# Dilated sample attention with its own places for rows and keys, and squares on ScalarE, in a two-layer decoder trunk

**Profiler page.** The page is one execution under the profiler, slowest core; times in us unless marked ns, Lnnn a source line. Parts: engine busy times, 40 slices in busy tenths (PEclk is TensorE's granted clock), DMA queues, the critical chain, the costliest instruction groups (busy, mean ns, idle before and its releaser), DMA issues.

```text
span 2394.7 us, 44104 instructions
## 1 busy us (share of the span) xinstructions
PE 2325.5 (97%) x19160; PEld 2285.4 (95%) x19160; DVE 1338.7 (56%) x1310; ACT 885.6 (37%) x729; POOL 164.5 (7%) x179
## 2 busy tenths in 40 slices
PE   7999998999999999999999988989999999999998
PEld 6999997999999999999999976979999999999998
DVE  7578556655445554455655672675554455544554
ACT  6433344433333333333453342543333333333332
POOL 0000212100000000000201023230000000000003
PEclk9999999999999999999999998999999999999999
DMA  6655764455555555555555465545555555555553
GB/s 239 199 189 175 230 204 166 158 177 180 184 178 176 181 181 181 176 179 182 184 167 193 156 203 185 186 162 176 175 178 184 182 175 177 182 184 176 176 181 119
DMA packets 376209, 433.22 MB, mean 181 GB/s; under 512 B 7936, under 2 KB 344144, under 8 KB 375582
## 3 DMA queue, kind: packets, MB, share of 16 engines
q1 hardware_dynamic: 365838, 397.50, 50.6%
q0 software_dynamic: 9552, 33.68, 4.0%
q10 hardware_dynamic: 720, 0.58, 0.1%
HBM read 426.21 MB, written 6.45 MB: 181 GB/s over the span
## 4 chain that ended last, share of the span: by engine, by line
PE 89%; DVE 5%; DMA 3%; ACT 2%; DVEq 1%; issue 0%; POOL 0%; SPq 0%; ACTq 0%
PE acc L724 28%; PE acc L726 28%; PE acc L725 28%; DVE wlo L1200 2%; ACT whi L436 1%; DVE xs L1249 1%; DMA raw<-in_pool_w_out 1%; PE acc L823 1%; DMA xs_flat<-in_cache_win_v 0%; PE acc L802 0%; DMA raw<-in_ffn_w_gate 0%; DMA raw<-in_mem_w_k 0%; DMA raw<-in_dil_w_o 0%; PE acc L803 0%; PE acc L804 0%
## 5 line engine op out<-in xcount | busy, mean ns | idle before, releaser
L1200 DVE TENSOR_TENSOR wlo<-raw,whi 128x2048 fp32r<-128x2048 f32 x372 | 856.2, 2304 | 569.1 <-ACT whi L436 548.0
L724 PE MATMUL acc<-xs,whi 128*128 128x264 f32 (+1 forms) x3776 | 1081.6, 286 | 7.2 <-DVE x L1255 4.5
L726 PE MATMUL acc<-xs,wlo 128*128 128x264 f32 (+1 forms) x3776 | 1073.6, 284 | 0.0
L725 PE MATMUL acc<-xs,whi 128*128 128x264 f32 (+1 forms) x3776 | 1072.8, 284 | 0.0
L436 ACT ACTIVATE whi<-raw 128x2048 fp32r<-128x2048 f32 x372 | 710.6, 1913 | 924.4 <-DMA raw<-in_ffn_w_up 327.8
L724 PEld LDWEIGHTS acc<-xs,whi 128*128 128x128 f32 x3776 | 709.9, 188 | 8.5 <-DVE x L1255 5.2
L726 PEld LDWEIGHTS acc<-xs,wlo 128*128 128x128 f32 x3776 | 713.8, 189 | 0.0
L725 PEld LDWEIGHTS acc<-xs,whi 128*128 128x128 f32 x3776 | 711.4, 188 | 0.2
L724 PE MATMUL acc<-hA,whi 128*128 128x264 f32 (+1 forms) x1216 | 346.9, 285 | 7.1 <-DVE x L1255 2.8
L726 PE MATMUL acc<-hA,wlo 128*128 128x264 f32 (+1 forms) x1216 | 345.7, 284 | 0.0
L725 PE MATMUL acc<-hA,whi 128*128 128x264 f32 (+1 forms) x1216 | 345.0, 284 | 0.0
(11 more groups left out here) (255 smaller groups left out, 1253.3 us busy)
## 6 DMA issues: line engine op xcount, KB each, us to landing
raw<-in_ffn_w_gate SPq DMA_DIRECT2D x88, 1024.0 KB, 5.0
raw<-in_ffn_w_up SPq DMA_DIRECT2D x88, 1024.0 KB, 5.0
raw<-in_ffn_w_down SPq DMA_DIRECT2D x88, 1024.0 KB, 5.3
raw<-in_dil_w_q SPq DMA_DIRECT2D x24, 1024.0 KB, 5.1
raw<-in_pool_w_in SPq DMA_DIRECT2D x16, 1024.0 KB, 5.3
raw<-in_pool_w_out SPq DMA_DIRECT2D x16, 1024.0 KB, 5.4
raw<-in_mem_w_v SPq DMA_DIRECT2D x8, 1024.0 KB, 7.8
raw<-in_mem_w_k SPq DMA_DIRECT2D x8, 1024.0 KB, 5.1
```

The source lines that it names most:

```text
L724: mm(out, w_hi, hi_, start=first, stop=False)
L725: mm(out, w_hi, lo_, start=False, stop=False)
L726: return mm(out, w_lo, hi_, start=False, stop=last)
L1200: v.tensor_tensor(wlo[:, n % NSPLIT, :], raw[:, n % NSPLIT, :], whi[:, n % NSPLIT, :].bitcast(F32), ALU.subtract).then_inc(lo_ready, 1)
```

**Starting point.**

| | before |
|---|---|
| median of 3 runs | 2397.09 us (2396.15 to 2398.17) |
| profiled execution, its time | 2396.78 us |
| its span in the trace | 2394.7 us |
| TensorE busy | 2325.5 us (97%) |
| VectorE / ScalarE / GpSimd busy | 1338.7 / 885.6 / 164.5 us |
| DMA moved | 433.22 MB, mean 181 GB/s |

**Computes.**

```python
def _dilated_mix(h, w_q, w_o, attend):
    n, length, _ = h.shape
    q = (h @ w_q).reshape(n, length, N_DIL_GROUPS, HEADS_PER_GROUP, HEAD_DIM)
    outs, lses = [], []
    for g, (w, d) in enumerate(DIL_PATTERNS):        # (128,1), (512,4), (2048,16)
        o, lse = attend(q[:, :, g], w, d)            # 129 keys for each sample and group
        outs.append(o.astype(jnp.float32))
        lses.append(lse)
    wts = jax.nn.softmax(jnp.stack(lses), axis=0)[..., None]
    o = jnp.sum(wts * jnp.stack(outs), axis=0).astype(h.dtype)
    return o.reshape(n, length, HEADS_PER_GROUP * HEAD_DIM) @ w_o
...
    y = xf * lax.rsqrt(jnp.mean(xf * xf, axis=-1, keepdims=True) + RMS_EPS)   # before each part
...
            x = x + _dilated_mix(h, dil_w_q[j], dil_w_o[j], attend)
            x = x + _mem_attend(_rmsnorm(x, norm_mem_q[l]), mem_k[l], mem_v[l], mem_w_q[l], mem_w_o[l])
            x = x + _swiglu(_rmsnorm(x, norm_ffn[l]), ffn_w_gate[l], ffn_w_up[l], ffn_w_down[l])
```

**Patch.** Each sample's keys and values get a place and a semaphore of their own (in `kx`, `xs_flat`, and the `raw` and `whi` slots of the third and fourth "do" block); turned keys overwrite the rows that they came from. The loads of most rows are issued without waiting for an earlier sample, and the load of the third "do" block waits for the first four samples' values. The last prompt head has a score place of its own, and the order of the stage on each engine is new. For the sums of squares, ScalarE now squares `x` behind each pair of high tiles, and GpSimd only adds.

```diff
-            def squares(done, width=T):
-                for j in range(8):
-                    done(j)
-                    src = x[:, 2 * j:2 * j + 2, 0:width]
-                    gp.tensor_tensor((sq if j else ssq)[:, :, 0:width], src, src, ALU.mult)
-                    eng.drain()
-                    if j:
-                        last = gp.tensor_tensor(ssq[:, :, 0:width], ssq[:, :, 0:width], sq[:, :, 0:width], ALU.add)
...
+            def add_squares(gen):
+                q = SQ0[gen]
+                for j in range(1, 8):
+                    eng.wait_ge(sq_ready, 8 * q + j + 1)
+                    gp.tensor_tensor(ssq[:, :, :], ssq[:, :, :], sq[:, :, :], ALU.add).then_inc(sq_added, 1)
...
+            def squares(gen, j, g):
+                q = SQ0[gen]
+                eng.wait_ge(acc_free, g + 1)
+                if j > 1 or j and q:
+                    eng.wait_ge(sq_added, 7 * q + j - 1)
+                nc.scalar.activation((sq if j else ssq)[:, :, :], x[:, 2 * j:2 * j + 2, :], ACT.Square).then_inc(sq_ready, 1)
...
             def high_tiles(gen, m0, g=None):
                 if g is not None:
...
                     nc.scalar.activation(xs[:, m, 0, :], x[:, m, :], ACT.Copy, scale=gains[:, c:c + 1]).then_inc(xs_high, 1)
+                if g is not None:
+                    squares(gen, m0 // 2, g)
...
             ffn(1)
+            for j in range(8):
+                upto(N0["f1d2"] + 3 * (j // 2) + 4)
+                squares("final", j, G0["f1d2"] + j)
...
-        CACHED += [(("dk", b), (b - 1) % 5 if b else 6) for b in range(TS)]
-        CACHED += [(("dv", b), (b + 7) % 5) for b in range(TS)]
+        CACHED += [(("dk", b), 15 + b) for b in range(TS)]
+        CACHED += [(("dv", b), 15 + TS + b) for b in range(TS)]
...
         def KTb(b):
-            home, at = ((kx, 0), (kx, 1548), (att, 0), (att, 1548))[b % 4]
+            home, at = ((att, 0), (kx, 0), (kx, 1548), (att, 1548))[b] if b < 4 else (xs_flat, (b - 4) * 1548)
             return home[:, at:at + 1548].rearrange("p (k j) -> p k j", k=12)
+        def shared_rows(kind, b):
+            late = (N0["do"] + 2) % NSPLIT, (N0["do"] + 3) % NSPLIT
+            if kind == "dk":
+                if b in (1, 2):
+                    return kx[:, (b - 1) * 1548 + 12:b * 1548]
+                return whi_flat[:, late[0], 0:1536] if b == 3 else xs_flat[:, (b - 4) * 1548 + 12:(b - 3) * 1548]
+            if b < 3:
+                return (raw[:, late[0], 0:1536], whi_flat[:, late[1], 0:1536], raw[:, late[1], 0:1536])[b]
+            return xs_flat[:, 4 * 1548:4 * 1548 + 1536] if b == 3 else KTb(b - 4).rearrange("p k j -> p (k j)")[:, 0:1536]
...
             def load_block(n):
...
+                if n == N0["do"] + 2:
+                    eng.wait_ge(v_used, VU0["dil"] + 4)
...
+        def scores_of(h):
+            return (kx[:, 3096:3864], xs_flat[:, 7744:8128]) if h == NH - 1 else (S[:, 0:768], S[:, 768:1152])
...
             load_cached(eng, ("dk", 0))
+            eng.wait_ge(scored, SC0["m0"] + TS)
+            for b in (1, 2):
+                load_cached(eng, ("dk", b))
...
+            eng.wait_ge(half_used, 2 * (N0["do"] - 1))
+            for key in (("dk", 3), ("dv", 0)):
+                load_cached(eng, key)
             eng.wait_ge(half_used, 2 * N0["do"])
-            for i, (key, _) in enumerate(later):
-                if i >= 5:
-                    kind, b = later[i - 5][0]
-                    if kind == "dk":
-                        eng.wait_ge(turned, TURN0["dk"] + 2 * (b + 1))
-                    else:
-                        eng.wait_ge(v_used, VU0["dil"] + b + 1)
+            for key in [("dk", b) for b in range(4, TS)] + [("dv", b) for b in range(1, 4)]:
                 load_cached(eng, key)
+            eng.wait_ge(scored, SC0["dil"] + 4)
+            for b in range(4, TS):
+                load_cached(eng, ("dv", b))
...
                 dil_turn_keys(0)
                 dil_scores(7)
+                dil_turn_keys(1)
+                dil_turn_keys(2)
                 dil_turn(6)
-                dil_turn_keys(1)
+                dil_turn_keys(3)
                 dil_out(6)
-                dil_turn_keys(2)
+                dil_turn_keys(4)
                 dil_turn(7)
-                dil_turn_keys(3)
+                dil_sample_scores(0)
                 dil_out(7)
-                dil_sample_scores(0)
-                dil_turn_keys(4)
                 dil_turn_keys(5)
+                dil_turn_keys(6)
                 dil_turn_samples(0)
-                dil_turn_keys(6)
                 dil_turn_keys(7)
+                dil_sample_scores(1)
                 dil_sample_values(0)
-                dil_sample_scores(1)
...
             dil_max(6)
-            dil_probabilities()
-            upto(N0["do"] + 2)
+            dil_max(7)
+            dil_probabilities(6)
             dil_turned()
-            dil_max(7)
+            dil_probabilities(7)
             dil_finish(6)
-            dil_probabilities()
-            upto(N0["do"] + 3)
             dil_turned()
             dil_finish(7)
...
-            upto(N0["do"] + 2)
             dil_keys(0)
-            softmax_exp(dil)
+            dil_exp(6)
             dil_keys(1)
-            softmax_exp(dil)
-            upto(N0["do"] + 3)
-            for b in range(2, 5):
+            dil_exp(7)
+            for b in range(2, 6):
                 dil_keys(b)
             dil_samples_exp(0)
-            for b in range(5, TS):
+            for b in range(6, TS):
                 dil_keys(b)
             dil_samples_exp(1)
```

More of the change, by code:

```diff
@@ L89 @@
     if _l == 0:
-        CACHED += [(("dk", b), (b - 1) % 5 if b else 6) for b in range(TS)]
-        CACHED += [(("dv", b), (b + 7) % 5) for b in range(TS)]
+        CACHED += [(("dk", b), 15 + b) for b in range(TS)]
+        CACHED += [(("dv", b), 15 + TS + b) for b in range(TS)]
 CACHED_SLOT = dict(CACHED)
-CACHED_LAND, _c = {}, [0] * 15
+CACHED_LAND, _c = {}, [0] * 31
 for _k, _s in CACHED:
@@ L111 @@
 SIDE = {"ut": 0, "kt": 2, "vt": 4}
+SQ0 = {"memq0": 0, "ffn0": 1, "kv": 2, "memq1": 3, "ffn1": 4, "final": 5}
 STAT = {"mem": 1, "mix0": 2, "memq0": 3, "ffn0": 4, "kv": 5, "memq1": 6, "ffn1": 7, "final": 8}
@@ L124, in sem @@
             return ctx.enter_context(nc.semaphore(name))
-        whi = sb("whi", [P, NSPLIT, BLK], F32R)
+        with nc.sbuf_tensor("whi", [P, NSPLIT, BLK], F32R) as whi:
+            pass
+        whi_flat = sb("whi_flat", [P, NSPLIT, BLK])
         with nc.sbuf_tensor("wlo", [P, NSPLIT, BLK], F32R) as wlo:
@@ L225, in trunk @@
         h_ready = sem("h_ready")
-        ssq_ready, stat_ready, std_ready = sem("ssq_ready"), sem("stat_ready"), sem("std_ready")
+        stat_ready, std_ready = sem("stat_ready"), sem("std_ready")
+        sq_ready, sq_added = sem("sq_ready"), sem("sq_added")
         xhi_ready, rows_summed, diag_ready = sem("xhi_ready"), sem("rows_summed"), sem("diag_ready")
@@ L237, in trunk @@
         v_used = sem("v_used")
-        cached_in = [sem(f"cached_in{i}") for i in range(15)]
+        cached_in = [sem(f"cached_in{i}") for i in range(31)]
         y_ready = sem("y_ready")
@@ L321, in cached @@
                 return home[:, at:at + BLK]
-            if s == 6:
+            if key == ("dk", 0):
                 return (mKT[:, 0, 0:2, :], mKT[:, 0, 2:4, :])[j].rearrange("p h t -> p (h t)") if j < 2 else mV[:, 0, 0, :]
-            return xs_flat[:, (3 * s + j) * MEMD:(3 * s + j + 1) * MEMD]
+            return shared_rows(*key)[:, j * MEMD:(j + 1) * MEMD]
         def load_cached(eng, key):
@@ L648, in _, with dil_exp @@
                 high_tiles("mix1", m)
-            dil = [(S[:, 0:768], S[:, 0:768], 0, 4), (S[:, 768:1152], S[:, 768:1152], 1, 5)]
+            def dil_exp(h):
+                c = 2 * (h == NH - 1)
+                softmax_exp([(part, part, c + i, 4 + c + i) for i, part in enumerate(scores_of(h))])
             for hp in range(4):
@@ L656, in _ @@
                     if hp and j in (0, 2):
-                        softmax_exp(dil)
+                        dil_exp(2 * hp - 2 + j // 2)
             gk = G0["dk"]
             def dil_keys(b):
[L662 to L667, removed]
+                if b in (0, 3):
+                    eng.wait_ge(s_ready, NH_MEM + (NH - 2 if b == 0 else NH))
                 for part in range(2):
@@ L670, in dil_keys @@
                     eng.wait_ge(turned, TURN0["dk"] + 2 * b + part + 1)
+                    if part:
+                        nc.scalar.copy(KTb(b)[:, :, P].rearrange("p (g k) -> p g k", g=NG),
+                                       KT[:, :, TP + b].rearrange("p (o k) -> p o k", o=1).to_broadcast([P, NG, KVH]))
                     copy_item(g, KTb(b)[:, 6 * part:6 * part + 6, 0:P],
@@ L836, in statistics @@
             def statistics(k, width=T, cols=0):
-                eng.wait_ge(ssq_ready, k - 2)
+                eng.wait_ge(sq_added, 7 * (k - 2))
                 for m in range(2 if width else 0):
```

(70 more changed lines are left out.)

**Outcome.** Run time went down by 0.93%.

The changed kernel takes 2375.4 us, median of four runs (2373.62 to 2379.2), beside 2396.94 us for the kernel before in the same comparison: a ratio of 0.9907, 95% interval 0.9895 to 0.992. That is 21.5 us less, where 7 us had been forecast.

What follows compares the result with a forecast made beforehand. TensorE was taken to bound nearly the whole kernel, leaving gains only where it stands idle. 2397.1 us less 11 for the sample stage's gaps plus 4 for the square gave 2390.1, stated as 2390 us, range 2383 to 2396.5.

Steps and rivals of the forecast that it cites:

- three gaps of TensorE's idle time: Sample stage: TensorE idle 5.6, 4.5 and 5.8 us; 1.5 us of the first and about 9.5 us of the others go.
- the square: "Do" stage: squaring on ScalarE lengthens the ScalarE-VectorE circle by 0.65 us an item, 4 us over about six items.
- The first gap: First window of the sample stage: TensorE idle 5.6 us, of which 1.5 us was counted as gain.
- a longer wait for the first head's turn: First window: second head's maximum runs ahead of first head's probabilities, delaying the first turn; two more key turns fill the gap.
- The value waits: Sample stage: gaps of 4.5 and 5.8 us waiting for first and later samples' values; about 9.5 us to go.
- GpSimd's saved work was off the path: Sums of squares: relieving GpSimd of work was claimed to gain no time; no term in the sum.

**Why the prediction was wrong.**

- **Main cause of the measured outcome.** The stage of the last prompt heads and the samples fell from 61.2 to 39.4 us, by 21.8 us in the two traces; the kernel gained 21.5 us. Of the stage's gain 13.4 us are idle time of TensorE that went (20.7 to 7.2 us) and 8.4 us are the same 526 instructions run faster, because the granted clock, which had fallen to 0.50 in three spells behind waits, was 0.96 on average in place of 0.83. With places and early loads alone the stage lost 14.2 us and the kernel 0.44%, with the new order alone 7.9 us and 0.33%, with both 22.9 us and 0.93%; each of the first two also moved the low parts of two weight blocks, so these shares overlap a little.
- **The step that failed: the sum counted waits and gave the clock no term.** It took 11 us for three gaps of TensorE's idle time. The rows it quoted had clocks of 0.85, 0.77 and 0.81 in them, and a stretch beside them stood at 0.50. With products that nothing reads put into the waits of the old kernel, the first four samples' values took 2.7 us where they had taken 5.1 us, and the kernel took 2392.98 us, 0.2% less, though work was only added. The Trainium skill, TensorE: Matmul & The Clock Gate, section "Part 1: The HAM clock gate", says that the two states are 1.2 and 2.4 GHz and that "the default state is throttled, and activity releases the throttle"; the trace agrees, with 0.50 and 1.00 as the two levels of granted clock. Of the 14.5 us by which the forecast gain fell short, 8.4 us are the clock's, 2.4 us are idle time in the gaps, and what is left, 3.7 us, is put down to the square, whose cost the whole kernel did not show.
- **The first gap was mis-sized: 1.5 us were to go, and 5.8 us went.** The prediction looked from 1419 us on, and against the idle time there it set a longer wait for the first head's turn. That wait lay ahead of its window: the stage had begun at 1409.4 us, with another 3.7 us of idle time (9.63 less 5.95) in which the turn waited 3.4 us for the first head's probabilities. Up to just behind the first samples' scores 9.3 us of idle time became 3.5 us. The first turn did come later, 11.4 us into the stage instead of 9.4, but the two key turns (1.5 and 1.6 us) stood in its wait, which shrank to 1.9 us. The second head's wait of 4.8 us went. VectorE's order has a part in that: before, it made the low part of a projection block (2.3 us) between the first head's probabilities and the second head's maximum, in the chain. With the old order of the heads, but that block behind the stage, the second head waited 2.7 us.
- **The value waits were right in kind, and a little too large.** The two gaps for cached values were to give 9.5 us; from the first samples' scores to the end of the stage idle time fell from 11.3 to 3.7 us, by 7.6 us, and no wait for values was left. The prediction had read the idle time of both gaps as waits for values; those were 6.9 us of it, and 2.4 us were waits for the samples' probabilities.
- **The square: right in place, too large in size, and wrong for the kernel.** It was to cost 4 us in the output projection. There it lengthened each item's circle by 0.53 us (7.05 in place of 6.52) and the projection by 2.6 us. But with all squares put back on GpSimd the kernel took 2375.99 us, the same as the full change. "GpSimd's saved work was off the path" was the wrong step: VectorE's low tiles took 765 ns on average with GpSimd multiplying and adding and 558 ns with it only adding, and the first memory attention with its projection was 1.4 to 1.9 us shorter than in the five traces with squares on GpSimd. There TensorE waited 1.1 us for `x` in place of 3.2 us, behind pairs of low tiles that had taken 2.1 us. The Trainium skill, SBUF — State Buffer, section "Who interferes with whom", says that a VectorE instruction with two SBUF inputs contends with a GpSimd instruction that reads SBUF; the low tile has two such inputs, and the trace agrees: every low tile over 0.5 us overlaps a GpSimd instruction, while the median stays at 489 ns.
- **Open.** The stage began between 1409.4 and 1414.2 us in the six traces, so a single trace settles no term of a microsecond outside the stage; that of the first memory attention stands because five traces agree on the longer time. Where the rest of the 2.6 us comes back is not shown. The 8.4 us of the clock are read off busy times; the added products show that the clock counts, and ended two of three spells, but no run removed the slow clock with all waits kept.

**What to carry to other kernels.**

Begin the window of a stage at its first instruction, found from the order of the code, and read three numbers in it: length, busy time and granted clock; a gap is worth its idle time and the slow work behind it. Price the second part from rows of the same work at either clock, here 5.1 and 2.7 us for the first four samples' values. Before calling an engine's work off the path, look whether another engine's instruction of one shape has two durations in the trace, as the low tile had.

**What was not expected of the hardware.**

TensorE's clock fell to 0.50 in three spells of the old stage. Ahead of the first it had waited 4.8 us for the second head's probabilities, ahead of the second 1.9 us for values, ahead of the third 2.0 us for the samples' probabilities; a wait of 3.4 us near the start of the stage was followed by none. Products that nothing reads, put into these waits, ended the first two spells and left a part of the third, with a clock of 0.67 while the last four samples' values ran. Two kernels with the same order and the same loads also differed in it: the full change had one spell (0.72 in its window from 1422 to 1428 us), and the same kernel with the squares of `x` back on GpSimd none (1.00 over the stage, 30.77 us busy beside 32.15).
